# Layer norm's mean taken off on TensorE for half the chunks, narrower convolution gates, new attend orders

**Profile.** One profiled execution on the slowest core, in us unless ns is written; L12 is line 12 of the kernel. 1 busy time (PEld: TensorE's weight loads), 2 busy tenths in 40 slices (PEclk: granted clock), 3 DMA queues, 4 the chain that ended last, 5 costly groups with the idle time before them and its releaser, 6 DMA issues. The chain is left out here.

```text
span 615.4 us, 14016 instructions; the slowest of 8 cores (609.5 to 615.4 us)
## 1 busy us (share of the span) xinstructions
PE 573.9 (93%) x4179; PEld 541.7 (88%) x4179; DVE 466.9 (76%) x882; ACT 387.9 (63%) x896; POOL 181.9 (30%) x194
## 2 busy tenths in 40 slices
PE   6899988799999999999999999998799899999992
PEld 5899988699999999999899997797598799999991
DVE  3667577468888899988999866888579576766775
ACT  4376745457877798877887765795544554444334
POOL 5216161373340123202223271367016200000042
PEclk8899998989999999999999999999899799999996
DMA  7767755301100100000010201222385066556502
GB/s 201 180 183 216 208 139 170 85 14 36 53 23 2 31 23 10 28 2 14 15 52 11 87 11 61 101 91 63 140 267 159 1 201 186 185 178 188 162 1 69
DMA packets 23913, 59.16 MB, mean 96 GB/s; under 512 B 3296, under 2 KB 11520, under 8 KB 23296
## 3 DMA queue, kind: packets, MB, share of 16 engines
q1 hardware_dynamic: 23408, 57.67, 31.5%
q10 hardware_dynamic: 432, 0.59, 0.4%
HBM read 53.91 MB, written 4.34 MB: 95 GB/s over the span
## 5 line engine op out<-in xcount | busy, mean ns | idle before, releaser
L929 ACT ACTIVATE room<-b_ring,neg_max 128x384 f32<-128x384 f32 (+2 forms) x128 | 74.1, 582 | 11.4 <-DVE neg_max L1221 10.2
L58 PE MATMUL m_banks<-m_h_hi,m_w_hi 128*128 128x260 f32 x256 | 73.6, 288 | 3.1 <-DVE m_h_lo L1649 3.1
L60 PE MATMUL m_banks<-m_h_hi,m_w_lo 128*128 128x260 f32 x256 | 73.4, 287 | 0.0
L59 PE MATMUL m_banks<-m_h_lo,m_w_hi 128*128 128x260 f32 x256 | 73.4, 287 | 0.0
L1218 DVE TENSOR_REDUCE b_cmax<-b_ring 128x1 f32<-128x384 f32 (+2 forms) x128 | 69.5, 553 | 4.8 <-PE b_ring L60 3.9
L1094 PE MATMUL b_pool<-identity,room 128*128 128x128 f32 (+1 forms) x416 | 64.4, 274 | 2.7 <-DVE o L1308 1.6
L423 DVE TENSOR_TENSOR p_tile_lo<-room,p_tile_hi 128x1024 fp32r<-128x1024 f32 (+2 forms) x30 | 37.7, 1261 | 27.6 <-ACT p_tile_hi L284 26.9
L1243 DVE TENSOR_TENSOR b_pt_lo<-b_pool,b_pt_hi 128x384 fp32r<-128x384 f32 x96 | 52.0, 552 | 7.3 <-ACT b_pt_hi L940 6.3
L1094 PEld LDWEIGHTS b_pool<-identity,room 128*128 128x128 f32 (+1 forms) x416 | 48.8, 137 | 9.5 <-issue 5.4
L940 ACT ACTIVATE b_pt_hi<-b_pool 128x384 fp32r<-128x384 f32 x96 | 45.9, 490 | 15.9 <-PE b_pool L1094 14.9
L834 POOL TENSOR_TENSOR spare<-spare,b_q_sines 32x260 f32<-32x260 f32 x16 | 11.8, 736 | 142.9 <-DVE spare L1231 142.6
(11 more groups left out here) (322 smaller groups left out, 1907.7 us busy)
## 6 DMA issues: line engine op xcount, KB each, us to landing
first_mix_raw<-w_mix SPq DMA_DIRECT2D x30, 512.0 KB, 4.3
m_raw<-w_mix SPq DMA_DIRECT2D x18, 512.0 KB, 4.5
room<-x_keys SPq DMA_DIRECT2D x14, 512.0 KB, 4.5
room<-w_own SPq DMA_DIRECT2D x11, 512.0 KB, 4.6
spare<-w_uq SPq DMA_DIRECT2D x16, 192.0 KB, 2.4
halo_latents_raw<-latents SPq DMA_DIRECT2D x5, 384.0 KB, 3.3
latents<-p_kv SPq DMA_DIRECT2D x3, 512.0 KB, 6.5
spare<-w_kv SPq DMA_DIRECT2D x4, 288.0 KB, 6.8
```

The lines of the kernel that those rows point to most:

```text
L58: nc.tensor.matmul(out, w_hi, x_hi, start=start, stop=False)
L59: nc.tensor.matmul(out, w_hi, x_lo, start=False, stop=False)
L60: return nc.tensor.matmul(out, w_lo, x_hi, start=False, stop=stop)
L929: nc.scalar.activation(p[:, at:at + w], ring[:, n % RING, 0:w], ACT.Exp, bias=own.nmax[:, u, h:h + 1], accum_out=own.csum[:, u, h, x:x + 1 ...
```

**Old kernel.**

| What | Value |
| --- | --- |
| time, median of 3 (range) | 616.16 us (615.72 to 616.94) |
| the profiled execution: its time, span of its slowest core | 616.92 us, 615.4 us |
| spans of the 8 cores | 609.5 to 615.4 us |
| busy: TensorE, VectorE, ScalarE, GpSimd | 573.9, 466.9, 387.9, 181.9 us |
| TensorE busy from 210 to 260 us (attention) | 49.94 of 50 us |
| TensorE busy from 420 to 440 us (attention's end), granted clock | 16.37 of 20 us, 0.83 |
| TensorE busy from 600 to 616 us (last norm), granted clock | 3.35 of 16 us, 0.69 |
| GpSimd's subtractions of `d_mean` (L1471), two a norm | 1768 and 1710 ns each |

**Task.**

```python
def layer_norm(x, g, b):
    xf = x.astype(jnp.float32)
    mu = jnp.mean(xf, axis=-1, keepdims=True)
    var = jnp.mean(jnp.square(xf - mu), axis=-1, keepdims=True)
    y = (xf - mu) * lax.rsqrt(var + LN_EPS) * g.astype(jnp.float32) + b.astype(jnp.float32)
...
def conv_mixer(h, w_in, conv_w, w_out):
    b_gate, c_gate, u, z = jnp.split(h @ w_in, 4, axis=-1)
    cu = jnp.pad(c_gate * u, ((0, 0), (CONV_K - 1, 0), (0, 0)))
    conv = cu[:, 0:L] * conv_w[0]
    for k in range(1, CONV_K):
        conv = conv + cu[:, k:k + L] * conv_w[k]
    return (b_gate * conv * jax.nn.silu(z)) @ w_out
...
    for i in range(DEPTH):
        if i % N_MIXERS == 0:
            out = mla_mixer(h, ...)
        else:
            out = conv_mixer(h, ...)
        h = layer_norm(DN_ALPHA * h + out, ln_g[i], ln_b[i])
```

**Modification.**

- In both norms, TensorE takes the mean off chunks 4 to 7: it multiplies the chunk by the identity into a PSUM bank, and adds `minus` (every element -1/128) times `d_mean`, whose rows are all alike. VectorE scales these four chunks out of PSUM. GpSimd's two subtractions go.
- VectorE takes the mean off chunks 0 and 1 before the root is refined, as before, and off chunks 2 and 3 after chunks 0 and 1 are scaled.
- A small `Ln` activation stands behind the last gate of the convolution.
- `keep_clock` ahead of the convolution has 12 matmuls, not 40.
- The tiles of two of the convolution's four parts (b and z) are made for the 256 own columns, not for 260.
- The four strings of the attention's order are others, with the same steps.

```diff
--- before.py
+++ after.py
@@ -562,25 +562,25 @@
 TENSOR_ORDER = (
-    "qkkvvkvkkvSSSSqvSSTvSqTTSSvSTvvSqTSTSTVTTSkkqSVTVSTTkSSTkVkTSVSqSSTSTVVTVSTSvSVVvSTvSSTTSkvkSvkSTSkVTVSTVTvkSTSvSTVqTSVT"
...
+    "qkkkvvvvkvkSSSqSvSSTSqTTSSTvSvSvSqTSTVTSTTSkkVqVTSTSTkVVTkSkVSSqVTSTSTTSVTSvVSSVSvvTSSTSSTkvvVTkkvVTVSTvSTkSSTvVTVqSTTST"
...
 SCALAR_ORDER = (
...
 VECTOR_ORDER = (
...
 POOL_TAIL = (
-    "GGGGLLXLLLLGXGGG"
+    "GGGLLXLLGLLXGGGG"
 )
@@ -1373,6 +1373,7 @@
         x, y, h, sq = (sb("m_" + n, [P, KD, OC]) for n in ("x", "y", "h", "sq"))
         total, var, rt, tmp = (sb("m_" + n, [P, OC]) for n in ("total", "var", "rt", "tmp"))
         c_mean, d_mean, half_means = sb("m_c_mean", [P, OC]), sb("m_d_mean", [P, OC]), sb("m_half_means", [P, P])
+        minus, warm = sb("m_minus_spread", [P, P]), sb("m_warm", [P, 1])
         means, ln, taps = sb("m_means", [P, P]), sb("m_ln", [P, LAYERS, 2, KD]), sb("m_taps", [P, KD, TAPS])
         c_s, cu, gate, mix = (sb("m_" + n, [P, 2, OC]) for n in ("c_s", "cu", "gate", "mix"))
         banks = ctx.enter_context(nc.psum_tensor("m_banks", [P, 8, 512], F32))
@@ -1398,6 +1399,8 @@
         SHIFTS = [slice(0, 2), slice(2, 4)] + [slice(m, m + 1) for m in range(KD // 2, KD)]
         shift_of = [n for n, of in enumerate(SHIFTS) for _ in range(of.start, of.stop)]
         pairs = [slice(2 * n, 2 * n + 2) for n in range(KD // 2)]
+        SHIFT_BANKS = [[4, 5, 0, 1], [0, 1, 2, 3]]
+        less_mean = lambda layer, m: banks[:, SHIFT_BANKS[layer][m - KD // 2], 0:cols_of(layer)]
         spread_out = lambda a, n: a.rearrange("p (a t) -> p a t", a=1).to_broadcast([P, n, a.shape[-1]])
 
 
@@ -1442,6 +1445,7 @@
         def _(pool):
             nc.gpsimd.memset(means[:, :], 1.0 / D).then_inc(set_, 1)
             nc.gpsimd.memset(half_means[:, :], 2.0 / D).then_inc(set_, 1)
+            nc.gpsimd.memset(minus[:, :], -1.0 / P).then_inc(set_, 1)
             adds = [0]
 
             def add(layer, m):
@@ -1463,12 +1467,6 @@
                 for m in range(1, KD - 1):
                     pool.wait_ge(centred, len(SHIFTS) * layer + shift_of[m] + 1)
                     add(layer, m)
-                pool.wait_ge(d_copied, 2 * layer + 2)
-                pool.wait_ge(centred, len(SHIFTS) * (layer + 1))
-                pool.wait_ge(squared, len(SHIFTS) * (layer + 1))
-                pool.wait_ge(meant, layer + 1)
-                for part in pairs[2:]:
-                    nc.gpsimd.tensor_tensor(of[:, part], of[:, part], spread_out(d_mean[:, 0:n], 2), ALU.subtract).then_inc(shifted, 1)
 
             norm(0)
             for m in range(1, KD, 2):
@@ -1539,9 +1537,11 @@
                         act.wait_ge(made, w + 1)
                         if f >= 2:
                             act.wait_ge(mixed, f - 1)
-                        nc.scalar.activation(gate[:, f % 2, 0:2 * P].rearrange("p (a t) -> p a t", t=P), in_segments(bank(w)[:, 0:OC])[:, :, HALO:], ACT.Silu).then_inc(silued, 1)
+                        nc.scalar.activation(gate[:, f % 2, 0:2 * P].rearrange("p (a t) -> p a t", t=P), in_blocks(bank(w)[:, 0:2 * P]), ACT.Silu).then_inc(silued, 1)
                         if f == KD - 1:
                             mix_hi(f)
+                            act.wait_ge(set_, 3)
+                            nc.scalar.activation(warm[:, :], means[:, 0:1], ACT.Ln)
                 else:
                     early_squares(int(w >= W_OUT), w % KD)
                 if w + SPLIT4 < TILES4:
@@ -1591,6 +1591,12 @@
                     nc.tensor.matmul(banks[:, 6, 0:n], means[:, :], y_of(layer)[:, KD - 1], start=False, stop=True).then_inc(meant, 1)
                     pe.wait_ge(squared, len(SHIFTS) * (layer + 1))
                     sum_squares(layer, KD - 1).then_inc(spread, 1)
+                    for m in range(KD // 2, KD):
+                        nc.tensor.matmul(less_mean(layer, m), own.ident[:, :], y_of(layer)[:, m], start=True, stop=False)
+                    pe.wait_ge(set_, 3)
+                    pe.wait_ge(d_copied, 2 * layer + 2)
+                    for m in range(KD // 2, KD):
+                        nc.tensor.matmul(less_mean(layer, m), minus[:, :], d_mean[:, 0:n], start=False, stop=True).then_inc(shifted, 1)
 
             keep_clock(nc, banks[:, 7, 0:2 * P], own.ident[:, :], own.o[:, 0, 0:2 * P], 4)
 
@@ -1601,8 +1607,11 @@
                 if w >= BANKS4:
                     pe.wait_ge(*taken(tiles[-1] - BANKS4))
                 if w == W_CONV:
-                    keep_clock(nc, bank(w)[:, 0:OC], g_hi[:, 0, 0:P], g_hi[:, 0, :], 40)
+                    keep_clock(nc, bank(w)[:, 0:OC], g_hi[:, 0, 0:P], g_hi[:, 0, :], 12)
                 hi, lo, n = (g_hi, g_lo, OC) if w < W_CONV else (h_hi, h_lo, OC) if w < W_OUT else (c_hi, c_lo, 2 * P)
+                gate_tile = W_CONV <= w < W_OUT and (w - W_CONV) % 4 >= 2
+                moved = (lambda a: in_segments(a)[:, :, HALO:]) if gate_tile else (lambda a: a)
+                out_of = (lambda at: in_blocks(bank(at)[:, 0:2 * P])) if gate_tile else (lambda at: bank(at)[:, 0:n])
                 for k in range(KD):
                     if w == 0 and k in FIRST_NEEDS:
                         pe.wait_ge(first_split, FIRST_NEEDS[k])
@@ -1612,7 +1621,7 @@
                         pe.wait_ge(c_split, k + 1)
                     cols = slice(k * P, k * P + P)
                     for at in tiles:
-                        last = split_matmul(nc, bank(at)[:, 0:n], w_hi[:, at % SPLIT4, cols], w_lo[:, at % SPLIT4, cols], hi[:, k], lo[:, k], k == 0, k == KD - 1)
+                        last = split_matmul(nc, out_of(at), w_hi[:, at % SPLIT4, cols], w_lo[:, at % SPLIT4, cols], moved(hi[:, k]), moved(lo[:, k]), k == 0, k == KD - 1)
                         if k == KD - 1:
                             last.then_inc(made, 1)
                 if w < W_CONV or w >= W_OUT:
@@ -1657,18 +1666,22 @@
                 nc.vector.scalar_tensor_tensor(v, banks[:, 7, 0:n], LN_EPS, t, ALU.add, ALU.subtract).then_inc(var_done, 1)
                 dve.wait_ge(squared, len(SHIFTS) * (layer + 1))
                 dve.wait_ge(d_copied, 2 * layer + 2)
-                for part in pairs[:2]:
-                    steps[0] += 1
-                    nc.vector.tensor_tensor(of[:, part], of[:, part], spread_out(d_mean[:, 0:n], 2), ALU.subtract).then_inc(dve_step, 1)
+
+                def shift(part):
+                    then(nc.vector.tensor_tensor(of[:, part], of[:, part], spread_out(d_mean[:, 0:n], 2), ALU.subtract))
+
+                shift(pairs[0])
                 dve.wait_ge(var_done, layer + 1)
                 dve.wait_ge(rooted, layer + 1)
                 then(nc.vector.tensor_tensor(t, r, r, ALU.mult))
                 then(nc.vector.scalar_tensor_tensor(t, t, -0.5, v, ALU.mult, ALU.mult))
                 then(nc.vector.scalar_tensor_tensor(r, t, 1.5, r, ALU.add, ALU.mult))
                 for m in range(KD):
+                    if m == 2:
+                        shift(pairs[1])
                     if m >= KD // 2:
-                        dve.wait_ge(shifted, 2 * layer + (m - KD // 2) // 2 + 1)
-                    nc.vector.scalar_tensor_tensor(of[:, m], of[:, m], ln[:, layer, 0, m:m + 1], r, ALU.mult, ALU.mult).then_inc(scaled, 1)
+                        dve.wait_ge(shifted, KD // 2 * layer + m - KD // 2 + 1)
+                    nc.vector.scalar_tensor_tensor(of[:, m], less_mean(layer, m) if m >= KD // 2 else of[:, m], ln[:, layer, 0, m:m + 1], r, ALU.mult, ALU.mult).then_inc(scaled, 1)
                     if layer == 0 and m % 2 == 0 and m:
                         h_low(m - 2)
                 if layer == 0:
@@ -1732,7 +1745,7 @@
                     elif kind == 2:
                         dve.wait_ge(made, w + 1)
                         dve.wait_ge(tapped, TAPS * (f + 1))
-                        nc.vector.tensor_tensor(to, to, in_segments(bank(w)[:, 0:OC])[:, :, HALO:], ALU.mult).then_inc(b_used, 1)
+                        nc.vector.tensor_tensor(to, to, in_blocks(bank(w)[:, 0:2 * P]), ALU.mult).then_inc(b_used, 1)
                     elif kind == 3:
                         dve.wait_ge(silued, f + 1)
                         dve.wait_ge(b_used, f + 1)
```

More of the change, by code:

```diff
@@ L564 @@
 TENSOR_ORDER = (
-    "qkkvvkvkkvSSSSqvSSTvSqTTSSvSTvvSqTSTSTVTTSkkqSVTVSTTkSSTkVkTSVSqSSTSTVVTVSTSvSVVvSTvSSTTSkvkSvkSTSkVTVSTVTvkSTSvSTVqTSVT"
-    "SvVTTVSTSTqVSTTSvSVTVTSTSTkkSkVTVTSVTTkSVVTSqSTSTTVTVVkSSTVVvSSTTqSTSTSTSvvSSTkkVSSvVTVTkSTVVvSTkSkvSvSTvSqTSVTSSTTvSTVT"
-    "SqVTSTTSVVSTTkSTkSkqSVTSVTVTSTSkSTSkVVqTSSTSTSVTVVSTqSTTSTSTTVVkSTSkVkSqVTVSTSTVTVkSkvSVTSSTTTVvTVvSTvwvwVTSVvSSTwvSvvSS"
-    "TkhTSakwxSTSTkxVTSwSVkxxTxVkSSTSVTVTSTSTSyVyVwTVTzTSySTTVVSTSTSyVTVTzVTTSTVTVTSywVTVzTVToVVuuwr"
+    "qkkkvvvvkvkSSSqSvSSTSqTTSSTvSvSvSqTSTVTSTTSkkVqVTSTSTkVVTkSkVSSqVTSTSTTSVTSvVSSVSvvTSSTSSTkvvVTkkvVTVSTvSTkSSTvVTVqSTTST"
@@ L569 @@
+    "SkTSqVVSTTTSVSTSTvSTSTVVSTkkSkVTSTSVVTTkSTqVVSTSTTVTVVSTkSVvVqTSTSTTSSvSTvSSTvSkvTVVSTkTSkVSvkSVSTvkSVTvSSqTSTSSTTSvSVVT"
```

(18 more changed lines are left out.)

**Forecast.** TensorE was taken to bound nearly all of the kernel, except the two norms' ends, where it waits for VectorE and ScalarE. Sum: 1.1 + 0.5 + 1.1 + 0.7 = 3.4 us off 616.2, so 612.8 us, range 610.2 to 615.6.

**Outcome.** Change in run time: -0.57%.

The changed kernel takes 612.77 us (median of 4, 612.05 to 612.93) against 616.12 us before: a ratio of 0.9943, 95% interval 0.9930 to 0.9957, so 3.35 us less. The forecast was 612.8 us. In three of the runs further down, two of the eight cores ran at a lower clock in the mix, so of those runs only the stages of the other six cores are read, and of all runs only the total times of executions without such cores.

A forecast was written before the change was run, and what follows sets the result against it.

The forecast's parts named there:

- First norm: End of the first norm: without GpSimd's subtraction beside it, the refinement's first step (1.54 us) gets shorter; 1.1 us off.
- only changes places: First norm: a VectorE subtraction, 1.25 us, moves behind chunk 1's scaling; TensorE's awaited low half stands behind chunk 2's: no gain.
- The pause of TensorE: TensorE's wait at the first norm's end, 3.1 us, shrinks to about 2.
- Clock behind the first norm: After the first norm: granted clock, 0.91, may stay up after a shorter pause; 0.5 us counted of 2 or so possible.
- Second norm: Very end: 1.28 us table load moves to the convolution, refinement's first step falls from 1.28 to about 0.44; net 1.1 us.
- the moved subtraction: Second norm: VectorE's moved subtraction, about 1 us without GpSimd beside it, delays the last six chunks.
- Gates: Convolution: 384 matmuls of about 0.119 us lose 4 of 260 columns; 0.7 us off.
- Orders: Attention's new orders: TensorE has almost no idle time mid-attention, ends could give or cost a microsecond or two; counted zero.

**Why the total was near, and which terms missed.**

The main cause is that GpSimd no longer works beside VectorE at the ends of the two norms. The first norm's end (from its last sum of squares to the convolution's first matmul) fell from 8.19 to 6.76 us, the convolution's first 48 matmuls from 7.49 to 6.33, and the second norm's end (to the last activation) from 9.67 to 8.34. With two GpSimd subtractions put back there, which no step of the norm waited for, the three took 8.14, 7.18 (median core) and 9.69 us. That takes back 1.38 + 0.85 + 1.35 = 3.58 us, against a measured gain of 3.35. At the second norm's end it is one of two causes, and the gain needs both: without the early `Ln` (and with the gates wide again), but with GpSimd still away, that end took 9.62 us.

- **First norm, 1.1 us forecast, 1.43 measured.** The forecast took 1.1 us off the refinement's first step, and that step fell from 1.53 to 0.43 us on core 0, as forecast. What was mis-sized is the term that moving one of VectorE's subtractions behind chunk 1's scaling only changes places, at 1.25 us each. That is a mean: beside GpSimd the first took 0.69 us and the second 1.81, and alone each takes 0.69. With the second gone from ahead of the refinement and GpSimd gone from beside it, the refinement started 1.13 us nearer to the copy of the mean (2.96 to 1.83 us on core 0); the subtraction that came back behind chunk 1 cost 0.81 us between the refinement's end and TensorE's first matmul (2.30 to 3.11 us). Sum: 1.10 + 1.13 - 0.81 = 1.42. The pause of TensorE became 1.4 us, where about 2 was forecast.
- **Clock behind the first norm, 0.5 us forecast, 1.16 measured.** That the clock may stay up was right, and the size was too small. Before, the granted clock fell to 1.2 GHz on all eight cores after a pause of 3.0 to 3.1 us, and now on none after 1.4 us; on cores 1 and 3, the slowest of the profiled execution, the 48 matmuls took 8.44 and 8.47 us and now 6.3. In the old kernel with 16 more clock-keeping matmuls and nothing else, the pause was 1.2 us, the clock stayed up on seven of eight cores, the 48 matmuls took 6.61 us on the median core, and the time fell to 0.9979 of before (0.9959 to 0.9998). So about 0.9 of the 1.16 us is the clock, and the eight matmuls of the mean aren't needed for it; the other 0.3 is not, and fits shorter waits for the operand's low halves within the 48 matmuls (at most 0.16 us at once on core 3 of the changed kernel, 0.43 on core 1 of the old one with 16 more). What decides on the clock stays open: after 2.9 us, in the changed kernel without its 12 clock-keeping matmuls, it fell on two cores of six, after 2.8 us, with the two GpSimd subtractions put back, on six of six, and in the old kernel with 16 more it fell on one core of eight after 1.2 us.
- **Second norm, 1.1 us forecast, 1.33 measured.** The forecast moved a 1.28 us piece ahead of the logarithm to the convolution. It was a table load of ScalarE, and it did move there: without the early Ln it was back and the norm's end took 9.62 us in place of 8.34. Of this, 0.13 us is paid in the convolution's output tiles. The refinement's first step gave 0.85, and the moved subtraction cost 0.78 us between the refinement's end and the last activation's (4.00 to 4.78 us on core 0), where about 1 was forecast: 1.28 + 0.85 - 0.78 = 1.35. Moving the load would have won next to nothing with GpSimd still there: before, the root was ready just 0.03 us after VectorE's second subtraction, which lasted 1.75 us beside GpSimd, and with the two GpSimd subtractions put back the end took 9.69 us though the load was out of its way.
- **Gates, 0.7 us forecast, 0.05 measured: the step that failed.** It took the time of a matmul as proportional to its columns, 4 of 260. But at full clock one matmul starts every 0.12 us at either width: 90 us of the convolution hold 751 matmuls before and after, and with the gates made wide again 720 matmuls took 86.46 us in place of 86.42. In this kernel each matmul comes with a weight load of its own (421 matmuls and 420 loads in 50 us); no run shows whether that sets the spacing.
- **Orders, 0 forecast.** The forecast counted nothing for attention's new orders. With the old orders in the changed kernel the gain was whole: 0.9932 of before (0.9908 to 0.9956), and 0.9943 (0.9930 to 0.9957) with the new ones.

So the total was near partly by luck: the 0.7 us of the gates wasn't there, the norms and the clock gave 1.2 us more than was counted, of which the output tiles took 0.1 back, and attention took 0.5 us longer on the median core, which is within the spread of the cores.

The moved subtraction looks like a loss, by an estimate from these rows that no run tests. In the changed kernel the refinement starts 1.21 us after VectorE's first subtraction, since it waits for the root. A second subtraction ahead of it would start 0.61 us after the first, as it did before, and take 0.69 us alone, so it would end at about 1.3 us, and the refinement started 0.08 us ahead of such an end before: 1.22 us. It would cost nothing there, and behind the scaling it costs 0.81 and 0.78 us.

Three rules of the Trainium skill bear on this. "SBUF — State Buffer", section "Who interferes with whom", says that a VectorE instruction with two inputs in SBUF contends with a GpSimd instruction that reads SBUF, and that the order of issue decides which of the two is blocked. The trace with the two GpSimd subtractions put back agrees: the VectorE subtraction that started 0.03 us earlier took its 0.69 us, the two refinement steps that started during GpSimd's work took 0.91 and 1.33 us in place of 0.43. "ScalarE: Activation LUTs", section "What ACT_TABLE_LOAD costs", gives 1283 ns for the load, and 2.66 us, with a drain, for a switch of tables. The traces show 1.28 us for the load and no drain: the logarithm starts 0.02 us after the load's end on core 0. "TensorE: Matmul & The Clock Gate", section "Back-to-back issue gap", says that in a stream of weight loads and matmuls the spacing is set by both. The 0.12 us at 256 and at 260 columns fits that and doesn't prove it.

**What to carry to other kernels.**

An engine off the path can still be the price of a step on it: where two instructions of the same size last 1.53 and 0.43 us, look at what ran beside the long one before counting the path's own steps. Two instructions with a mean of 1.25 us lasted 0.69 and 1.81: where neighbours collide, read each of them and not the mean. Price a narrower operand from the spacing of matmuls at two widths in the trace, not from its share of the columns. What follows a pause of TensorE belongs to the pause's price: 16 more matmuls with an unused result, in a pause of 3 us, saved some 1.3 us (0.1 to 2.5) though the convolution started no earlier.

**What was not expected of the hardware.**

- Who starts first counts: with the GpSimd subtractions put back, VectorE's subtraction, ahead by 0.03 us, was not slowed (0.69 us), and the next two steps were (0.91 and 1.33 us for 0.43), though GpSimd wrote a tile that no other instruction touched. In the kernel before, VectorE's first subtraction, ahead by 0.09 us, took 0.69 us and its second 1.81.
- The spacing of matmuls at full clock, 0.12 us, is the same for 256 and 260 moving columns.
- With the 12 clock-keeping matmuls left out, after the same pause of 2.9 us, the clock fell to half on two cores and stayed at full on four of the same run; in the old kernel with 16 more of them, after 1.16 us, it still fell on one core of eight.
